# VectorE block transposes behind regrouping loads, larger rings and a later gate-weight load in an eight-core hybrid encoder layer

### What is the reference?

```python
h = rmsnorm(x, g_norm)
z = h @ w_in                                   # 1024 -> 5888 columns
u_f, gate_f, qkv_na, gate_na, q_ca, gate_ca, g_merge = split(z)
y_f  = (Re FFT2(u_f over positions, channels) * silu(gate_f)) @ w_f_out
y_na = (neighbourhood_attention(q, k, v, rpb) * silu(gate_na)) @ w_na_out
y_ca = (attention into 256 memory tokens * silu(gate_ca)) @ w_ca_out
gm = sigmoid(g_merge)                          # three gates of 1024 columns
merged = gm[0] * y_f + gm[1] * y_na + gm[2] * y_ca
return rmsnorm(x + merged @ w_out, g_final)
```

### What was edited?

1. hT, FT, abT and mT no longer come from transposing DMAs. mT, abT and FT: the source is stored to a DRAM buffer, four regrouping loads place it so that column group q lies on partitions 32q to 32q+31, and one VectorE instruction transposes its 32x32 blocks. abT is done in two parts (neighbourhood and memory). For hT x itself is loaded regrouped, and normalised with reciprocal deviations kept from the spectral stage (RSA), so the main stage has no Square and no power for it. The weights' rows are permuted on the host to match.
2. The sample units get rings of 4 loads (GCS), 3 natural and 6 mirror stores (YNS, YMS) and three pairs of PSUM banks; their stores are issued by GpSimd.
3. Columns of the merge gates in Win are loaded behind the first sample units' stores; the branch weights follow. The first stage's weights Wf1 are loaded first.
4. The gate for branch F is computed one tile earlier.

```diff
-        TB = lambda J: (6, 7) if J < 17 or J % 2 == 0 else (0, 1)
+        TB = lambda J: (6, 7) if J < 17 else ((6, 7), (0, 1), (2, 5))[(J - 17) % 3]
-PRO = {-4: range(17, 22), -3: range(22, 27), -2: range(27, 31), -1: range(31, 35)}
+PRO = {-4: range(17, 23), -3: range(23, 29), -2: range(29, 35)}
+        GCS = ring('gcs', [o_M + 35872, o_M, o_M + 4096, o_M + 8192], [128, 2, 2, 392], BF16)
+        YMS = at('yms', o_M + 59104, [128, 24, 196], BF16)
+        YNS = ring('yns', [o_M + 68512 + 1568 * i for i in range(3)], [128, 4, 196], BF16)
...
         def pool_weights(pool, v):
-            if v >= 1 and v % 3 == 1 and v < 49:
+            if v % 6 == 1 and v < 49:
...
-                pool.dma_start(out=Win[k][:, 2752 * h:2752 * (h + 1)], ...).then_inc(s_win, 16)
+                pool.dma_start(out=Win[k][:, 0:GM_OFF], in_=w_in[k * 128:(k + 1) * 128, 384:384 + GM_OFF]).then_inc(s_win, 16)
...
         def pool_main(pool):
+            pool.wait_ge(s_rc, 16)
+            for J in range(17, NU):
+                y_store(pool, J)
+                if 18 <= J < 26:
+                    k = J - 18
+                    pool.dma_start(out=Win[k][:, GM_OFF:5504], in_=w_in[k * 128:(k + 1) * 128, 384 + GM_OFF:5888]).then_inc(s_wg, 16)
+                if J in (26, 28, 30):
+                    w_, d_ = {26: (Wf, w_f), 28: (Wn, w_n), 30: (Wc, w_c)}[J]
+                    pool.dma_start(out=w_, in_=d_.rearrange("(k p) n -> p k n", p=128)).then_inc(s_wl, 16)
...
+        def regroup(sp, dst, via, landed):
+            v4 = via.rearrange("(a i) (q c) -> q i a c", a=4, q=4)
+            for q in range(4):
+                sp.dma_start(out=dst[32 * q:32 * q + 32], in_=v4[q]).then_inc(landed, 16)
+
+        def block_transpose(dve, dst, src, done):
+            dve.transpose(out=dst.rearrange("p k (a i) -> p a k i", a=4), in_=src.rearrange("p a (k j) -> p a k j", j=32)).then_inc(done, 1)
...
         def pe_main(pe):
-            pe.wait_ge(s_win, 16 * 16)
+            pe.wait_ge(s_win, 16 * 8)
+            pe_rstd(pe, 1)
+            pe.wait_ge(r_ev, 2)
...
                 if i == 0:
+                    pe.wait_ge(s_wg, 16 * 8)
                     pe.wait_ge(s_wl, 16 * 3)
...
         def dve_main(dve):
...
                 if M:
-                    dve_norm(dve, i, 6, ..., m_abn)
+                    dve_norm(dve, i, 6, ..., m_abn, m_naw)
+                if 4 <= f < NT_ALL:
+                    dve_hT(dve, f)
                 dve_unit(dve, i, 0)
...
                 dve_unit(dve, i, 1)
+                if A:
+                    dve.wait_ge(m_fm, 64 * (n + 1))
+                    W(dve, m_y, 6 * i + 2)
+                    block_transpose(dve, FT, FB2, m_ft)
+                if O:
+                    dve.wait_ge(m_mgm, 64 * i)
+                    W(dve, m_o, 2 * (i - 1))
+                    block_transpose(dve, MTP, MG2, m_mt)
+                if M:
+                    dve.wait_ge(m_nam, 64 * (i + 1))
+                    W(dve, m_y, 6 * (i - 1) + 4)
+                    block_transpose(dve, ABT[:, 0:3, :], ABN2, m_abt)
                 dve_unit(dve, i, 2)
...
         def sp_main(sp):
...
                 if i >= 1:
                     sp.wait_ge(m_a, 4 * i)
-                    W(sp, m_o, 2 * (i - 1))
-                    sp.dma_start_transpose(out=MTP, in_=MG).then_inc(m_mt, 16)
-                if 4 <= f < NT_ALL:
-                    sp.wait_ge(m_xn, f + 1)
-                    W(sp, m_g, 6 * (f - 5) + 6)
-                    sp.dma_start_transpose(out=HT[f % 5], in_=XN).then_inc(m_ht, 16)
+                    W(sp, m_mgm, 64 * (i - 1))
+                    sp.dma_start(out=dmg[:, :], in_=MG).then_inc(m_mgw, 16)
+                if 0 <= i < NT_ALL:
+                    sp.wait_ge(m_abn, i + 1)
+                    W(sp, m_nam, 64 * i)
+                    sp.dma_start(out=dan[:, :], in_=AB[:, 0:384]).then_inc(m_naw, 16)
+                if i >= 1:
+                    sp.wait_ge(m_mgw, 16 * i)
+                    W(sp, m_mt, i - 1)
+                    regroup(sp, MG2, dmg, m_mgm)
+                if 0 <= i < NT_ALL:
+                    sp.wait_ge(m_naw, 16 * (i + 1))
+                    W(sp, m_abt, i)
+                    regroup(sp, ABN2, dan, m_nam)
...
-                    sp.dma_start_transpose(out=ABT, in_=AB).then_inc(m_abt, 16)
...
-                    sp.dma_start_transpose(out=FT, in_=FB).then_inc(m_ft, 16)
+                if 0 <= i + 2 < NT_ALL:
+                    sp.wait_ge(m_fx, i + 3)
+                    W(sp, m_fm, 64 * (i + 2))
+                    sp.dma_start(out=dfb[:, :], in_=FB).then_inc(m_fw, 16)
+                    sp.wait_ge(m_fw, 16 * (i + 3))
+                    W(sp, m_ft, i + 2)
+                    regroup(sp, FB2, dfb, m_fm)
```

More of the change, by code:

```diff
@@ L16 @@
 OFF = dict(gf=0, q=384, k=768, v=1152, gna=1536, qca=1920, gca=2176)
-SCRATCH = 8192
-BASE = 8320
+SCRATCH = 4096
+BASE = 4224
 KINDS = {
@@ L61, in _f_perm, with _chunk_order @@
     return np.array(ch + mir)
+def _chunk_order(n):
+    k, q, j = np.meshgrid(np.arange(n // 128), np.arange(4), np.arange(32), indexing='ij')
+    return (q * (n // 4) + 32 * k + j).reshape(-1)
 def _build_etabs(rpb):
@@ L123, in _k1s, with _group @@
     return list(range(4 * j, min(4 * j + 4, H)))
+def _group(J):
+    n, q = (3, J) if J < 17 else (6, J - 17)
+    return (n - 1 - q % n) * 4
 def _mpos(J, i):
-    return (2 - (J - 1) % 3) * 4 if i == 0 else (2 - J % 3) * 4 + 4 - i
+    return _group(J - 1) if i == 0 else _group(J) + 4 - i
 def _mirrored(J, half):
@@ L151 @@
 N_PB = [[sum(len(_k1s(k)) > h for k in range(J + 1)) for J in range(len(UNITS))] for h in range(2)]
-N_GC = [sum(1 + (len(_k1s(k)) > 1) for k in range(J + 1) if k % 2 == J % 2) for J in range(len(UNITS))]
-N_YM = [sum(_has_mirror(k) for k in range(J) if k % 3 == J % 3) for J in range(len(UNITS))]
+N_GC = [sum(1 + (len(_k1s(k)) > 1) for k in range(J + 1) if k % 2 == J % 2) for J in range(17)]
+N_YM = [sum(_has_mirror(k) for k in range(J) if k % 3 == J % 3) for J in range(17)]
+N_GCS = [sum(1 + (len(_k1s(k)) > 1) for k in range(17, J + 1) if (k - J) % 4 == 0) for J in range(len(UNITS))]
+N_YMS = [sum(_has_mirror(k) for k in range(17, J) if (k - J) % 6 == 0) for J in range(len(UNITS))]
 TILE_OF = {78 + 3 * J: J for J in range(17)}
 TILE_OF_J = [78 + 3 * J for J in range(17)]
-PRO = {-4: range(17, 22), -3: range(22, 27), -2: range(27, 31), -1: range(31, 35)}
+PRO = {-4: range(17, 23), -3: range(23, 29), -2: range(29, 35)}
 NU = len(UNITS)
@@ L247, in build_nc @@
         gmm_t = at('gmm_t', o_M + 75264, [128, 8], F32)
-        SA = ring('sa', [o_M + 75328 + 32 * i for i in range(4)], [128, 2], F32)
-        SS = ring('ss', [o_M + 73216 + 32 * i for i in range(4)], [128, 1], F32)
+        SA = at('sa', o_M + 77760, [128, 2 * NPAIR], F32)
+        REP = ring('rep', [o_M + 78688, o_M + 79200], [128, 128], F32)
+        RSA = at('rsa', o_M + 80736, [128, 512], F32)
         SSF = ring('ssf', [o_M + 75520 + 32 * i for i in range(2)], [128, 1], F32)
@@ L299, in build_nc @@
         s_ym = [sem('y_mirror_stored%d' % i) for i in range(3)]
+        s_gcs = [sem('gs_loaded%d' % i) for i in range(4)]
+        s_yns = [sem('ys_natural_stored%d' % i) for i in range(3)]
+        s_yms = [sem('ys_mirror_stored%d' % i) for i in range(6)]
         s_rneg = sem('R_negated')
@@ L310, in build_nc @@
         m_xp = [sem('xp_loaded%d' % i) for i in range(4)]
-        m_hp = [sem('hTp_landed%d' % i) for i in range(4)]
+        m_mgw, m_naw, m_caw, m_fw = sem('mrg_in_dram'), sem('abn_in_dram'), sem('abc_in_dram'), sem('fb_in_dram')
+        m_mgm, m_nam, m_cam, m_fm = sem('mrg_regrouped'), sem('abn_regrouped'), sem('abc_regrouped'), sem('fb_regrouped')
+        m_abt2 = sem('abT_ca_transposed')
         s_rc = sem('R_copied')
@@ L403, in pe_unit2 @@
                 pe.wait_ge(a_ht, 2 * NTILE)
-            pe.wait_ge(s_gc[J % 2], 16 * N_GC[J])
-            done = J if J <= 17 else J - 1
+            if J < 17:
+                pe.wait_ge(s_gc[J % 2], 16 * N_GC[J])
+                gc, done = GC[J % 2], J
+            else:
+                pe.wait_ge(s_gcs[(J - 17) % 4], 16 * N_GCS[J])
+                gc, done = GCS[(J - 17) % 4], max(17, J - 2)
             W(pe, t_ea, T_A[done])
@@ L420, in pe_unit2, with pe_rstd @@
                             sl = m if kind == 's' else (m // 2 if m % 2 == 0 else 17 + m // 2)
-                            mm = pe.matmul(bk[TB(J)[p]][:, kk * 196:kk * 196 + 196], lhsT=Rt[64 * p:64 * p + 64, sl, 2 * ri + s_, :, :].rearrange("c d k -> c (d k)"), rhs=GC[J % 2][64 * p:64 * p + 64, kk, s_, 196 * ri:196 * ri + 196], start=(s_ == 0 and ri == 0), stop=(ri == 1 and (s_ == 1 or not both)))
+                            mm = pe.matmul(bk[TB(J)[p]][:, kk * 196:kk * 196 + 196], lhsT=Rt[64 * p:64 * p + 64, sl, 2 * ri + s_, :, :].rearrange("c d k -> c (d k)"), rhs=gc[64 * p:64 * p + 64, kk, s_, 196 * ri:196 * ri + 196], start=(s_ == 0 and ri == 0), stop=(ri == 1 and (s_ == 1 or not both)))
```

(126 more changed lines are left out.)

197 lines of the change are left out of this document (92 added, 105 removed).

### Where does the old version spend its time?

The page is one execution under the profiler, slowest core; times in us unless marked ns, Lnnn a source line. Parts: engine busy times, 40 slices in busy tenths (PEclk is TensorE's granted clock), DMA queues, the critical chain, the costliest instruction groups (busy, mean ns, idle before and its releaser), DMA issues.

```text
span 4236.4 us, 101207 instructions; the slowest of 8 cores (4218.1 to 4236.4 us)
## 1 busy us (share of the span) xinstructions
PE 3982.8 (94%) x34368; PEld 2355.6 (56%) x34368; DVE 2551.9 (60%) x4653; ACT 1950.2 (46%) x3935; POOL 325.7 (8%) x561
## 2 busy tenths in 40 slices
PE   5667579999999999999999999999999999999998
PEld 3444345555555555555555555555555555555554
DVE  5667436665665666666566666666665666666565
ACT  4445334444444444444444444444444444444443
POOL 2221100000000000000000000000000000000000
PEclk9899789999999999999999999999999999999999
DMA  8999844333333433433333333334333433433332
GB/s 223 256 250 296 219 107 94 89 82 89 94 83 83 95 89 83 88 94 83 83 95 89 86 87 94 87 80 94 89 85 86 97 88 80 92 89 86 85 82 59
DMA packets 561362, 456.50 MB, mean 108 GB/s; under 512 B 460384, under 2 KB 497440, under 8 KB 552224
## 3 DMA queue, kind: packets, MB, share of 16 engines
q1 hardware_dynamic: 516096, 337.47, 34.5%
q0 software_dynamic: 25904, 86.86, 7.1%
q10 hardware_dynamic: 18864, 25.70, 1.7%
HBM read 274.34 MB, written 93.59 MB: 87 GB/s over the span
## 4 chain that ended last, share of the span: by engine, by line
PE 88%; DMA 8%; issue 1%; DVE 1%; ACT 1%; POOL 0%; SPq 0%; ACTq 0%; DVEq 0%; POOLq 0%
PE ps L758 45%; PE ps L764 11%; PE ps L798 11%; PE ps L782 10%; PE ps L793 3%; PE ps L900 3%; DMA gd_p<-gs 2%; DMA gc<-gd_p 2%; PE ps L893 1%; PE ps L374 1%; DMA ym<-ym 1%; DMA rs<-c_rt 1%; PE ps L822 1%; DMA Wf<-w_in 1%; DMA ebs<-eb 0%
## 5 line engine op out<-in xcount | busy, mean ns | idle before, releaser
L758 PE MATMUL ps<-Win,hT 128*128 128x512 bf16 (+2 forms) x10240 | 2108.7, 353 | 1.7 <-ACT Pn L978 1.7
L758 PEld LDWEIGHTS ps<-Win,hT 128*128 128x128 bf16 x10240 | 978.0, 98 | 859.6 <-issue 5.9
L1018 DVE SCALAR_TENSOR_TENSOR tr<-tr,ps 128x512 f32<-128x512 f32 x512 | 352.5, 688 | 736.5 <-ACT tr L919 731.1
L919 ACT ACTIVATE tr<-ps 128x512 f32<-128x512 f32 x512 | 304.5, 595 | 532.2 <-PE ps L758 532.2
L764 PE MATMUL ps<-hT,Win 128*128 128x128 bf16 x8192 | 527.4, 221 | 11.2 <-ACT yn L442 11.2
L764 PEld LDWEIGHTS ps<-hT,Win 128*128 128x128 bf16 x8192 | 476.1, 99 | 42.2 <-issue 12.7
L798 PE MATMUL ps<-Wo,mT 128*128 128x512 bf16 x2048 | 488.4, 382 | 8.6 <-DMA mT<-mrg 7.5
L1018 DVE SCALAR_TENSOR_TENSOR ta<-ta,ps 128x512 f32<-128x512 f32 x256 | 176.1, 688 | 275.0 <-ACT ta L919 274.2
L798 PEld LDWEIGHTS ps<-Wo,mT 128*128 128x128 bf16 x2048 | 190.5, 98 | 229.1 <-issue 13.2
L919 ACT ACTIVATE ta<-ps 128x512 f32<-128x512 f32 x256 | 153.4, 599 | 354.1 <-PE ps L758 354.1
L966 ACT ACTIVATE Pn<-ps 128x512 bf16<-128x512 f32 x512 | 264.9, 605 | 78.8 <-PE ps L793 78.8
(11 more groups left out here) (114 smaller groups left out, 4420.5 us busy)
## 6 DMA issues: line engine op xcount, KB each, us to landing
xl<-xp SPq DMA_DIRECT2D x66, 512.0 KB, 3.8
x<-xp SPq DMA_DIRECT2D x32, 1024.0 KB, 13.7
x<-xs SPq DMA_DIRECT2D x32, 1024.0 KB, 14.1
yp<-xl POOLq DMA_DIRECT2D x64, 512.0 KB, 3.1
xe<-xs SPq DMA_DIRECT2D x64, 512.0 KB, 4.0
xl<-xs SPq DMA_DIRECT2D x64, 512.0 KB, 3.9
ys<-xl POOLq DMA_DIRECT2D x64, 512.0 KB, 3.1
xe<-xp SPq DMA_DIRECT2D x61, 512.0 KB, 4.0
```

Source lines behind the costliest of these rows:

```text
L758: mm = pe.matmul(bk[bank][:, 0:n_], lhsT=h[:, k, :], rhs=Win[k][:, col:col + n_], start=(k == 0), stop=(k == 7))
L919: act.activation(out=dst, in_=bk[BG[u % 2]], func=AF.Tanh, scale=0.5).then_inc(m_t, 1)
L1018: dve.scalar_tensor_tensor(out=dst, in0=dst, scalar=1.0, in1=bk[BY], op0=ALU.add, op1=ALU.mult).then_inc(m_m, 1)
```

### How long did it take before?

| | before |
|---|---|
| three timed executions | 4242.86, 4620.06, 4796.72 us |
| the profiled execution's own time | 4237.94 us |
| its span (slowest core; cores 4218.1 to 4236.4) | 4236.4 us |
| PE / PEld busy | 3982.8 us (94%) / 2355.6 us (56%) |
| DVE / ACT / POOL busy | 2551.9 (60%) / 1950.2 (46%) / 325.7 us (8%) |
| DMA | 456.50 MB, mean 108 GB/s |
| HBM read / written | 274.34 / 93.59 MB |
| q1 hardware_dynamic (the transposes and most loads) | 516096 packets, 34.5% |
| chain that ended last | PE 88%, DMA 8%, issue 1%, DVE 1%, ACT 1% |

### Did it help?

The kernel now needs 2.0% more time.

The change made the kernel slower: the ratio to the kernel before is 1.0199, 95% interval 1.0166 to 1.0232.

The account below looks back on a forecast made before the run. The prediction took TensorE to bound most of the run, so only the front could shorten: 4238 - 25 (front) - 25 (transition) + 12 (hop stalls) = 4200 us, range 4135 to 4290 us, with 0.68 for within 2%.

Parts of the forecast that it names:

- TensorE bounds the main stage, so it can't get shorter: Main stage, about 85% of the span: TensorE busy all 1000 us from 1000 to 2000 us, none of its matmuls removed.
- VectorE's added work does not become the bound: Main stage: about 3,072 more transpose columns a tile, at most 3.8 us, on 17.5 us of work in 28.5 us.
- The hops fit almost, at 0.1 us of stall a tile, 12 us in all: Main stage: store, four regrouping loads and VectorE turn almost fit into 7.4 us, adding 12 us in all.
- The sentence that named the other side: SyncE's queue waits for each store; abT and mT 1 us late in 128 tiles, about 4330 us; slower by over 2%: 0.15.
- The 7.4 us from ab's completion to its matmul: Main stage: ab ready at 1525.6 us, its matmul at 1533.0; the time a store, four loads and VectorE turn have.
- 25 us in the front for the gate weights, 25 us in the transition (50 us of waits gone, half given back to the moved load): Before the main stage: 6.3 MB leaves the DMA-bound spectral stage, saving 25 us; larger rings save 25 us net in the transition.

### Why was the prediction wrong?

The forecast was 4200 us, within 2% of before; the kernel took about 4322, 2.0% more. The main cause: the activations that had been transposed by one DMA each (fb of branch F, mrg, the merged branches, and ab, the attention output, in two parts) now pass through a DRAM store, a wait, four regrouping loads and a VectorE transpose; SyncE issues all the stores and loads and does the waits between them, in one fixed order. They land late, VectorE waits for them in its own fixed order, and the matmuls on the attention output start late. The main stage takes 0.84 us more a tile on average over its 128 tiles, 106 us: some 12 us of it are two tiles at the changes of sequence, where TensorE waits for memory keys that the same queue loads late, and nearly all the rest are late transposed activations. With VectorE transposing straight out of its own tiles, and all stores, loads and transposes still there, the kernel took 4228 us in place of 4322.

- "TensorE bounds the main stage, so it can't get shorter": right. No run had less than 28.39 us a tile, which is the kernel before.
- "VectorE's added work does not become the bound": right. The kernel before with transposes of the same sizes added took 4242.92 us. Their price of at most 3.8 us was a little low: the five transposes of a tile last 4.0 us together (a 1024-column one 1.22 us, but the three smaller ones 0.57, 0.57 and 0.43 us, more than their columns say), and VectorE's busy time per 1000 us went from 613 to 723. The Trainium skill's page "VectorE: DVE Perf Modes", section "The three transpose paths", states that VectorE's path transposes 32x32 blocks only, not 128x128. The traces show one instruction for a whole tile and not its blocks; the regrouping that the kernel does ahead of these instructions is the part that cost the time.
- "The hops fit almost, at 0.1 us of stall a tile, 12 us in all": this step failed. The main stage lost 0.84 us a tile, 106 us, and the drain behind the last tile 6 us more. The sentence that named the other side (SyncE waits for each store, abT and mT 1 us late in each tile, 4330 us) had the mechanism and nearly the size, and was given too small a chance. The 7.4 us from ab's completion to its matmul was compared with the hop as if SyncE were free. It is not: it came to mrg's store 1.6 to 1.7 us late in the mean, since it was on fb's hop, and issued abn's loads only behind mrg's. With fb's store and loads moved to GpSimd mrg's store came 0.14 us after mrg and the kernel took 4256 to 4264 us, so some 62 of the 84 us hang on that one hop's place in SyncE's queue.
- The hop's own length was not what failed. Before, abT's transposing DMA landed in 2.8 us. After, on the slowest core and in medians, the store of ab takes 2.1 us to land, four loads take 1.7 us to issue and 1.8 more to land, and the transpose takes 0.57 us: 6.2 us, which fits into the 7.4. The Trainium skill's page "DMA: Bandwidth & Descriptors", section "Anatomy of one DMA — SWDGE (gpsimd) path", states about 2 us of fixed cost for each DMA that GpSimd issues, mostly for confirming that the write has landed. The trace agrees in size, for SyncE's DMAs too: the store of 96 KB took 2.1 us, a load of 24 KB 1.8 us, and the hop pays this twice, one behind the other.
- "25 us in the front for the gate weights, 25 us in the transition (50 us of waits gone, half given back to the moved load)": the sum was too high, 29 us of 50, and the parts were off. With the gate load put back alone the spectral stage ended 43 us later, not 25, and the transition was 38 us shorter, so the load gave back 38 us, not 25, and moving it won 5 us. The rest of the change took 23 us out of the transition, not 50. The 25 us were the load's 6.3 MB at the mean rate of the stretch, 251 GB/s; by the DMA queue that has the load, 69.1% busy with it and 27.2% without in 100 us, 7.58 MB apart, an estimate is 35 us of all 16 DMA engines. A load that is moved from one stretch with full DMA engines into the next has hardly moved at all.

### What carries over to other kernels?

When a transposing DMA is replaced by store, regroup and transpose, write down for each hop when the issuing queue is free, not only how long the hop takes: the queue's waits for one hop are delays for the next. A load or store whose matmuls come a tile later has no place ahead of one that is needed now; another queue for it was worth some 60 us here. If the engine that waits also feeds the bottleneck, its idle share says nothing: VectorE stood a quarter of the time, and still the landings that it waited for in its fixed order cost most of the 0.84 us a tile. What is loaded only once in a long while (here the memory keys, twice) shares the queue too: its 12 us don't show in a tile taken at random.

### What did the runs show of the hardware?

- SyncE was held for 0.34 us by a plain store and 0.43 us by a regrouping load in the median, against 1.2 to 1.3 us by a transposing DMA. Single loads of abn held it for up to 1.99 us: the four took 2.85 and 2.91 us in the two tiles shown, 2.0 us in the mean of 110 tiles, and 1.8 us with fb's hop on GpSimd; what sets it was not tested.
- After TensorE had stood for 4.28 us, its granted clock was 0.50 (1.2 GHz, the lower of its two levels) from 2420 to 2425 us of core 7: four matmuls that take 0.60 us otherwise took 1.01 us.
- A VectorE block transpose of bf16 took 0.43, 0.57 and 1.22 us in the mean for 256, 384 and 1024 columns.
- The gate loads (768 KB in SBUF each, converted from f32 on the way) took 24.5 us in the median to land, and the sample units' 196 KB loads beside them 12.3 us against 7.1 without.
